# RWKV-7 layer on eight cores: another static issue order for the four chains of the chunked recurrence

## The diff under test

Both groups keep their 64 ticks and their distance of 32. Every step gets another tick: the inverse ends at tick 56 and not 62, the solve begins at tick 14 and not 0, and its gathering steps now lie up to tick 74, past the period's end. `all_steps` therefore looks at two periods for each tick. No operation, buffer or semaphore is added or taken away; what changes is the order in which each engine issues.

```diff
-        inverse_at = {"b": 0, "m16": 8, "t": 13, "u2": 14, "w2": 16, "wT2": 19, "u4": 21, "w4": 24, "wT4": 33,
-                "u8": 35, "w8": 41, "wT8": 43, "u16": 44, "w16": 46, "wT16": 47, "u32": 48, "w32": 50, "wT32":
-                52, "u64": 55, "wT64": 62}
-        solve_at = {"z0": 0, "r0": 7, "d0": 11, "r1": 14, "d1": 17, "zn": 23, "k": 30, "tok": 40, "rhs_k": 45,
-                "rhs": 48}
-        solve_full_at = {"z0": 0, "r0": 5, "d0": 7, "r1": 12, "d1": 13, "zn": 14, "rb": 16, "rk": 21, "Y": 31,
-                "centred": 36, "var": 38, "k": 43, "recip0": 44, "tok": 45, "rhs_k": 49, "recip1": 54, "rhs":
-                55}
+        inverse_at = {"b": 0, "m16": 8, "t": 10, "u2": 13, "w2": 15, "wT2": 19, "u4": 20, "w4": 29, "wT4": 31, "u8": 33,
+                "w8": 36, "wT8": 38, "u16": 39, "w16": 40, "wT16": 43, "u32": 44, "w32": 46, "wT32": 49, "u64": 50,
+                "wT64": 56}
+        solve_at = {"z0": 14, "r0": 19, "d0": 30, "r1": 38, "d1": 40, "zn": 45, "k": 54, "tok": 66, "rhs_k": 71, "rhs":
+                74}
+        solve_full_at = {"z0": 14, "r0": 17, "d0": 20, "r1": 23, "d1": 26, "zn": 29, "rb": 31, "rk": 36, "Y": 43, "centred":
+                48, "var": 50, "k": 54, "recip0": 56, "tok": 66, "rhs_k": 71, "recip1": 72, "rhs": 74}
...
-            for n in range(PERIOD * (NI + 1) + OFFSETS[-1]):
+            for n in range(PERIOD * (NI + 2) + OFFSETS[-1]):
                 for g in range(NG):
-                    i, at = divmod(n - OFFSETS[g], PERIOD)
-                    if 0 <= i < NI:
-                        for name in inverse_steps[at]:
-                            do(name, i, g)
+                    of, at = divmod(n - OFFSETS[g], PERIOD)
+                    for i, tick in ((of - 1, at + PERIOD), (of, at)):
+                        if 0 <= i < NI:
+                            for name in inverse_steps[tick]:
+                                do(name, i, g)
                 for g in range(NG):
-                    i, at = divmod(n - OFFSETS[g], PERIOD)
-                    if 0 <= i <= NI:
-                        for name in (solve_full if full(i - 1) else solve_short)[at]:
-                            of = i if name in GATHER else i - 1
-                            if 0 <= of < NI:
-                                do(name, of, g)
+                    of, at = divmod(n - OFFSETS[g], PERIOD)
+                    for period, tick in ((of - 1, at + PERIOD), (of, at)):
+                        if 0 <= period <= NI:
+                            for name in (solve_full if full(period - 1) else solve_short)[tick]:
+                                i = period if name in GATHER else period - 1
+                                if 0 <= i < NI:
+                                    do(name, i, g)
```

More of the change, by code:

```diff
@@ L1487, in recur @@
         OFFSETS = (0, 32)
-        at_tick = lambda table: [[name for name, t in table.items() if t == tick] for tick in range(PERIOD)]
+        at_tick = lambda table: [[name for name, t in table.items() if t == tick] for tick in range(2 * PERIOD)]
         inverse_steps, solve_short, solve_full = at_tick(inverse_at), at_tick(solve_at), at_tick(solve_full_at)
         def all_steps(do):
-            for n in range(PERIOD * (NI + 1) + OFFSETS[-1]):
+            for n in range(PERIOD * (NI + 2) + OFFSETS[-1]):
                 for g in range(NG):
-                    i, at = divmod(n - OFFSETS[g], PERIOD)
-                    if 0 <= i < NI:
-                        for name in inverse_steps[at]:
-                            do(name, i, g)
-                for g in range(NG):
-                    i, at = divmod(n - OFFSETS[g], PERIOD)
-                    if 0 <= i <= NI:
-                        for name in (solve_full if full(i - 1) else solve_short)[at]:
-                            of = i if name in GATHER else i - 1
-                            if 0 <= of < NI:
-                                do(name, of, g)
+                    of, at = divmod(n - OFFSETS[g], PERIOD)
[3 more added lines that the diff above has]
+                                do(name, i, g)
+                for g in range(NG):
+                    of, at = divmod(n - OFFSETS[g], PERIOD)
[5 more added lines that the diff above has]
+                                    do(name, i, g)
         of_pair = lambda g: slice(g * GP, (g + 1) * GP)
```

## The program it belongs to

```python
def rwkv7_step(state, inp):
    r, w, k, v, a, b = inp
    sa = jnp.einsum('bhij,bhj->bhi', state, a)
    state = state * w[:, :, None, :] + sa[..., None] * b[:, :, None, :] + v[..., None] * k[:, :, None, :]
    y = jnp.einsum('bhij,bhj->bhi', state, r)
    return state, y
...
    _, y = lax.scan(rwkv7_step, jnp.zeros((B, H, N, N), f32), xs)
```

## Baseline

| | |
|---|---|
| time, median of 3 | 1533.76 us (1532.83 to 1557.51) |
| profiled execution, its own time | 1530.7 us |
| its span on the slowest core | 1529.0 us (cores: 1508.5 to 1529.0) |
| PE busy | 1336.4 us, 87% |
| PE weight loads busy | 1186.0 us, 78% |
| DVE busy | 975.9 us, 64% |
| ACT busy | 795.5 us, 52% |
| POOL busy | 561.8 us, 37% |

### Its profile

The page is one execution under the profiler, slowest core; times in us unless marked ns, Lnnn a source line. Parts: engine busy times, 40 slices in busy tenths (PEclk is TensorE's granted clock), DMA queues, the critical chain, the costliest instruction groups (busy, mean ns, idle before and its releaser), DMA issues. The chain is left out here.

```text
span 1529.0 us, 36577 instructions; the slowest of 8 cores (1508.5 to 1529.0 us)
## 1 busy us (share of the span) xinstructions
PE 1336.4 (87%) x15026; PEld 1186.0 (78%) x15026; DVE 975.9 (64%) x1502; ACT 795.5 (52%) x1436; POOL 561.8 (37%) x486
## 2 busy tenths in 40 slices
PE   1599899889989999894999999999989977699996
PEld 0588888778877788683898888889878746699885
DVE  3337866886799723164766767667666625667776
ACT  2346666666665322332666676666654424444443
POOL 3213313331465422643444354443533420134432
PEclk9999999999999999996999999999999978899998
DMA  4324532443456852286112222123211007166550
GB/s 126 96 56 108 117 91 92 118 113 93 135 158 192 209 158 96 71 264 216 58 58 86 69 75 85 58 85 107 78 57 43 29 28 222 58 186 184 165 165 28
DMA packets 151763, 169.52 MB, mean 111 GB/s; under 512 B 8798, under 2 KB 134958, under 8 KB 151598
## 3 DMA queue, kind: packets, MB, share of 16 engines
q1 hardware_dynamic: 151598, 167.18, 37.2%
HBM read 115.11 MB, written 52.04 MB: 109 GB/s over the span
## 5 line engine op out<-in xcount | busy, mean ns | idle before, releaser
L1544 POOL TENSOR_TENSOR tT<-att_b,masks_memory 128x1024 f16<-128x1024 f32 x32 | 75.9, 2371 | 258.0 <-DVE att_b L1742 258.0
L1703 DVE CAST_PREDICATED t<-masks_memory,bank_inv 128x512 f16<-128x512 uint32 x128 | 90.7, 709 | 117.7 <-PE bank_inv L1871 117.5
L1645 ACT ACTIVATE u<-bank_inv 128x512 f16<-128x512 f32 x192 | 114.7, 598 | 60.7 <-PE bank_inv L1852 50.2
L563 POOL TENSOR_TENSOR arena<-arena 128x256 f32<-128x256 f32 x64 | 51.9, 811 | 235.8 <-ACT arena L704 214.9
L2070 POOL TENSOR_TENSOR w_split<-w_raw,w_split 128x1024 fp32r<-128x1024 f32 x22 | 76.2, 3464 | 169.3 <-ACT w_split L2167 169.3
L1050 PE MATMUL pK<-mix_even,weights 128*128 128x256 f32 x768 | 117.3, 305 | 18.4 <-issue 18.4
L1050 PE MATMUL pK<-mix_odd,weights 128*128 128x256 f32 x768 | 121.3, 311 | 0.9 <-POOL mix_odd L572 0.9
L1050 PEld LDWEIGHTS pK<-mix_even,weights 128*128 128x128 f32 x768 | 105.0, 198 | 22.1 <-issue 18.7
L1050 PEld LDWEIGHTS pK<-mix_odd,weights 128*128 128x128 f32 x768 | 107.8, 202 | 5.3 <-POOL mix_odd L572 1.1
L1703 DVE CAST_PREDICATED tT<-masks_memory,bank_inv 128x512 f16<-128x512 uint32 x128 | 90.6, 708 | 8.2 <-PE bank_inv L1871 8.1
L857 DVE SCALAR_TENSOR_TENSOR mix_raw<-mix_raw,vec,y_both 128x256 f32<-128x256 f32 x128 | 87.6, 748 | 0.6
(11 more groups left out here) (310 smaller groups left out, 3822.1 us busy)
## 6 DMA issues: line engine op xcount, KB each, us to landing
scratch_rows<-arena SPq DMA_DIRECT2D x64, 386.0 KB, 3.8
w_raw<-in_ffn_w_in_dram SPq DMA_DIRECT2D x44, 512.0 KB, 5.4
first_rows<-scratch_rows SPq DMA_DIRECT2D x16, 772.0 KB, 4.6
rows<-scratch_rows SPq DMA_DIRECT2D x16, 772.0 KB, 4.5
w_raw<-in_ffn_w_out_dram SPq DMA_DIRECT2D x22, 512.0 KB, 6.2
xb<-in_x_dram SPq DMA_DIRECT2D x8, 1024.0 KB, 10.2
y_normed<-y_both SPq DMA_DIRECT2D x8, 1024.0 KB, 10.0
y_both<-y_normed SPq DMA_DIRECT2D x7, 1028.0 KB, 8.9
```

The source lines that it names most:

```text
L563: G.tensor_tensor(out_rows[i][:, :, SA:SA + C], kk[i][:, :].rearrange("q (c t) -> q c t", t=C), ex[i][:, PRE, :, 0:C], ALU.mult).then_inc( ...
L1544: G.tensor_tensor(tT16[g][i % 2][:, :, :], att_b[g][:, :, :], start[:, :].unsqueeze(1).to_broadcast([P, GH, C]), ALU.mult).then_inc(tT_rea ...
L1645: nc.scalar.activation(out, in_, ACT.Copy, scale=scale).then_inc(took["act"][chain_of[name]][g], 1)
L1703: V.copy_predicated(halves_of_heads(table, m, part), halves(mask.bitcast(u32), m, part).unsqueeze(1).to_broadcast([P, GH, HC // m, m]), b. ...
```

## A guess before measuring

TensorE was taken to bound the recurrence, busy 29.13 of 31 us of a period. A gain of 22 us from shorter waits less 4 us lost at the end gave -18 us: 1516 us, range 1499 to 1538.

## Timing with the edit

Change in run time: +3.2%.

The new order is slower: 1582.38 us (median of 4, 1577.78 to 1587.62) against 1533 us before, ratio 1.032 with a 95% interval of 1.0278 to 1.0363. The comparisons here leave disturbed runs out; the undisturbed ones of the kernel before are 1532.83 and 1533.76 us in this comparison.

What follows compares the result with a forecast made beforehand.

Steps and rivals of the forecast that it cites:

- TensorE is the limit and works at full clock, VectorE and ScalarE have room: In the recurrence: TensorE busy 29.13 of 31 us of a period, VectorE and ScalarE about 21, GpSimd 14.
- No work is added or removed, and an order can change only TensorE's waiting at the head of its list: Recurrence: same work; only TensorE's waits change, three per half period: r0 0.22 us, u16 0.32, t 0.26.
- A half period takes 15.5 us: Recurrence: first and last tT lie 15.5 periods apart, 481.2 us, so half a period takes 15.5 us.
- Of three waits in each half period two would go: Waits of r0 and t go, u16's stays, u8 gets a short one: net 0.7 us per half period, 22 us over some 31.
- the 0.5 us that the prediction added for time hidden behind them: Three waits per half period: each was said to hide about 0.17 us more than shown, about 1.3 us together.
- the 0.6 us that it gave back: Each half period: 0.6 us kept as loss, for u16 exposed behind att_b's 1.33 us eviction and a short wait at u8.
- 4 us lost at the end, 6.8 at most: Last solve starts 14 of 64 ticks later and overlaps less with the second group's inverse: 4 us taken, 6.8 at most.
- The way to the other side: VectorE and ScalarE queue up, 1556 us: Rival, each half period: 0.5 us more wait and the full tail, about 1556 us; slower by over 2% given 0.05.

## Review

### Why the prediction was wrong

Predicted were 1516 us (1499 to 1538) against about 1534 before; measured were 1582. **The main cause is the load of each chunk's rows and values, which the new order requests 4.9 to 6.9 us ahead of its use, TensorE's wait for it included, instead of 15.7 us, while it takes about 5 us to land.** TensorE waited for it 25 times, 39.5 us in all on the slowest core and 36.3 us on average over the cores, and its clock fell behind the longer waits. With a third buffer, which lets nearly every load go a chunk earlier (and moves one load of output weights), the new order took 1534.8 us, 48 us less; the same edit in the old order changed nothing (1536.2 us); and in the old order a load released late, by one wait more, took 1616.8 us against 1535.

- *TensorE is the limit and works at full clock, VectorE and ScalarE have room.* Right for the engines in the steady part, and left unfinished.
- *No work is added or removed, and an order can change only TensorE's waiting at the head of its list; three such waits were priced, all for ScalarE, VectorE or GpSimd.* This is the step that failed. The wait of `b` for its load was put at nothing, without a reason; it measured 39.5 us in 25 waits, and 48 us in all with what it did to the clock. The prediction looked at the engines' order and not at the fifth list that the order drives, the DMA queue's. That `zn` releases a load stood in the code, and how far ahead of `b` it came stood in the tables: 41 ticks before, 19 after.
- *A half period takes 15.5 us.* Too long: that mean includes the last chunks, which also make output and take 21 to 25 us. The steady half period was 14.65 us.
- *Of three waits in each half period two would go, the one for `w8`'s reading would stay and `u8` get a short one, 0.7 us net.* The size was right: with the load out of the way the half period was 13.94 instead of 14.65 us, and over the first 27 of them 20.7 us were won (376.1 against 396.8 us from the first `tT` to the 28th, means of 8 cores). The forecast was 22 us for 31 of them. The working behind it is in part luck. All three waits went, the one for `w8`'s reading too: those for `tT`, for `w8`'s reading and for `z0`'s copy fell from 28, 30 and 28 times to 1, 3 and 2. They had shown 0.26, 0.32 and 0.22 us, 0.80 us together, and the gain was 0.71 us. So neither the 0.5 us that the prediction added for time hidden behind them nor the 0.6 us that it gave back shows, and the two errors cancel.
- *4 us lost at the end, 6.8 at most.* The term was too small by 12 us in the stretch behind the last `tT` alone: it took 358.3 us in the new order with three buffers against 342.2 us before (means of 8 cores), 16 us more. 14 of 64 ticks were priced with the mean period of 31 us, but the last chunks have one of about 48 us (24.5 and 23.9 us for the last two intervals of `tT` before), and 14 ticks of that are 10.6 us by this estimate; the rest of the 16 us was not taken apart. Within the last four intervals before it another 5.2 us were lost (89.7 against 84.5 us, means of 8 cores), 1.4 of them in the one wait for a load that the third buffer leaves. The new full table has only one block, `w4`, between `d1` and `zn` of chunk 14, where the old one had two or three, and TensorE waits there for `U`, over all of the last chunks 8.4 us in 6 times against 2.4 us in 5. The clock, which the kernel before kept at 1.00 in these four intervals on every core, was 0.96 on average there. So even without the late loads nothing is won: what the steady part gains the last three chunks give back.
- *The way to the other side: VectorE and ScalarE queue up, 1556 us.* It didn't happen in this order, since with the third buffer TensorE was busy 30.83 of 31 us. A queue at ScalarE does exist in a neighbour: with the solve moved back by 14 ticks TensorE waited 77 us for ScalarE and the kernel took 1638 us.

TensorE's waits for a load in front of `b` (total us, times, longest), in the kernel after and then in the version with the third buffer:

```profile
PE bank_inv L1796 <- DMA first_rows<-values: 20.7, 13, 2.8
PE bank_inv L1796 <- DMA vals<-values: 18.8, 12, 2.8
```

```profile
PE bank_inv L1824 <- DMA first_rows<-values: 2.3, 1, 2.3
```

The Trainium skill, page "DMA: Bandwidth & Descriptors", section "Rules for kernel authors", says to issue a DMA early and to wait on its semaphore late, so that its fixed cost overlaps with compute. The traces agree: the same load with the same time to landing (4.8 us for the values before and after) cost TensorE nothing when it was issued 15.7 us ahead, and 1.6 us on average at about 5 us.

The third buffer saves 41.6 us between the first and the last `tT` (507.3 against 465.7 us, means of 8 cores), and all of it lies ahead of the 28th (417.8 against 376.1 us). The waits for loads add up to 36.3 us on average; how the 41.6 us divide between waits and clock stays open, since a late `b` also hides some of the waits that would have come behind it. Open too is why the recurrence began 5.7 us later (702.1 against 696.4 us on average) when all instructions ahead of it are the same. Each figure is of one execution; the other versions of the old order began at 698.2 and 698.4 us, those of the new at 700.0 and 701.8 us, and no run was made for it.

### What to carry to other kernels

When an order of issue is changed, every consumer of the ticks counts, also the loads: for each double-buffered load, take the distance from the step that frees the buffer to the step that reads the new data, and hold it against the load's time to landing in the trace, not its median alone. Here 41 ticks had been worth 15.7 us and 19 ticks were worth about 4, the 5.1 us from issue to use without the wait of 1.03. An order that packs the limiting engine more tightly shortens this distance a second time, since the same ticks then pass in less time (32 of them in 13.94 and not 14.65 us). And price the ends of a pipeline with the period that holds there: the last chunks took 21 to 25 us for each half and not 14.65.

### What the runs showed of the hardware

TensorE's clock fell behind waits of less than 3 us, in a stretch where the engine was otherwise busy most of the time. In the kernel after, ahead of the wait of 2.66 us, the window of 975 to 980 us stood at 1.00; the window with the wait had 0.70 and the next one 0.61, with TensorE busy for all of its 5.00 us; at 990 us it was 1.00 again. (Of the granted clock 0.5 is the level of 1.2 GHz and 1.00 that of 2.4 GHz; a value between them is the mean of a window that holds both.) The half period with the next wait, of 2.76 us, took 18.93 us (`tT` at 986.52 and 1005.45), 5.0 us more than the 13.94 us without waits. Not all of the 5.0 us is the price of that wait, for the half period also holds the end of the slow stretch behind the wait of 2.66 us. Half periods with a wait of 1.03 us kept the clock and took 15.03 us (`tT` at 841.79 and 856.82), 1.1 us more. The Trainium skill, page "TensorE: Matmul & The Clock Gate", section "HAM oscillation — how this bites in real kernels", tells of the same pattern, a DMA wait between blocks of matmuls after which the clock falls and the next block starts slow. These traces agree in the pattern, with the old order's late loads too (0.83 in the window from 917 us).

The wait need not be one for a DMA. In the new order with the third buffer the window of 1140 to 1145 us, with TensorE busy for 2.80 of 5.00 us, still stood at 1.00, and behind a wait of 1.70 us for VectorE the next one had 0.66. And many short waits did less to the clock than few long ones: with the solve moved back, TensorE waited 77 us in 120 waits of at most 1.6 us, and in windows of 31 us from 762 to 1227 us the clock never stood under 0.94. With the late load in the old order it waited 58.7 us in 25 waits of up to 4.1 us, and the same windows had 0.83 to 0.97.
